# Delta-rule inversion: the identity is added by VectorE as the masked product leaves PSUM, instead of by TensorE

### What is the reference?

```python
def delta_rule_chunked(q, k, v, g, beta):
    ...
    decay = jnp.exp(jnp.where(incl, g[..., :, None] - g[..., None, :], -jnp.inf))
    k_beta = k * beta[..., None]
    lower = jnp.where(strict, jnp.einsum('...ik,...jk->...ij', k_beta, k) * decay, 0.0)
    eye = jnp.eye(CHUNK, dtype=q.dtype)
    t_inv = lax.linalg.triangular_solve(eye + lower, jnp.broadcast_to(eye, lower.shape),
                                        left_side=True, lower=True, unit_diagonal=True)
    w = t_inv @ (k_beta * jnp.exp(g)[..., None])
    u = t_inv @ (v * beta[..., None])
    attn = jnp.where(incl, jnp.einsum('...ik,...jk->...ij', q, k) * decay, 0.0)
    def step(state, xs):
        ...
        v_new = uc - wc @ state
        out = (qc * jnp.exp(gc)[..., None]) @ state + ac @ v_new
        ...
```

### What was edited?

VectorE evacuates X and adds the identity on the way, so `xs` holds X + I. The products of T and of U with it are then the new T and U themselves. ScalarE copies both out of PSUM. The identity products go, U of level 6 is computed like the others instead of by four transposes, and in the Newton step 2 I is added by VectorE. The last copy (`keep_u`) moves from VectorE to ScalarE.

```diff
             def level_t(rnd, half, l):
                 ...
                 mm.then_inc(t_ps[half], 1)
-                if l < LEVELS - 1:
-                    add_identity_product(ps_u[half], 0, ut[half], n)
-                    for x in range(n):
-                        mm = e.matmul(q(ps_u[half], x), xs[half][:, x], ut[half][:, x], start=False, stop=(x == n - 1))
-                    mm.then_inc(u_ps[half], 1)
+                for x in range(n):
+                    mm = e.matmul(q(ps_u[half], x), xs[half][:, x], ut[half][:, x], start=True, stop=True)
+                mm.then_inc(u_ps[half], 1)
             def newton_r(rnd, half):
                 ...
-                e.wait_ge(ut_ok[half], 6 * rnd + 5)
-                for x in range(n):
-                    tr = e.matmul(of4(ps_u[half])[:, x:wide(x, n)], tt[half][:, x], sh.ident_r[:, 0:wide(x, n) - x], start=True, stop=True)
-                tr.then_inc(u_ps[half], 1)
                 ...
-                e.matmul(ps_x[half][:, 0:n * P], sh.ident_r[:, 0], sh.ident_r[:, 0].unsqueeze(1).broadcast_to([P, n, P]), start=True, stop=False)
-                add_identity_product(ps_x[half], 1, tt[half], n, first=False)
+                e.matmul(ps_x[half][:, 0:n * P], sh.ident_r[:, 1], tt[half][:, 0:n].rearrange("p c n -> p (c n)"), start=True, stop=False)
             def newton_u(rnd, half):
                 ...
-                add_identity_product(ps_x[half], 0, ut[half], n)
                 for x in range(n):
-                    mm = e.matmul(q(ps_x[half], x), xs[half][:, x], ut[half][:, x], start=False, stop=(x == n - 1))
+                    mm = e.matmul(q(ps_x[half], x), xs[half][:, x], ut[half][:, x], start=True, stop=True)
 # VectorE
-            def add_t(rnd, half, l):
+            def add_to_x(rnd, half, l, unit):
                 n = len(lanes(rnd, half))
-                e.wait_ge(t_ps[half], 6 * rnd + l)
-                e.tensor_tensor(tt[half][:, 0:n], tt[half][:, 0:n].bitcast(F32), of4(ps_x[half])[:, 0:n], ALU.add).then_inc(tt_ok[half], 1)
+                e.wait_ge(x_ps[half], 7 * rnd + l)
+                e.tensor_tensor(xs[half][:, 0:n], of4(ps_x[half])[:, 0:n], unit.unsqueeze(1).broadcast_to([P, n, P]), ALU.add).then_inc(xs_ok[half], 1)
             ...
-                if k in range(K_LEVEL + 1, K_R, 2):
-                    add_t(rnd, half, (k - K_LEVEL) // 2 + 1)
+                if k in range(K_LEVEL, K_R - 1, 2):
+                    add_to_x(rnd, half, (k - K_LEVEL) // 2 + 1, sh.ident)
+                if k == K_R:
+                    add_to_x(rnd, half, LEVELS, twice[:])
             ...
-                if k == K_U:
-                    keep_u(rnd, half)
 # ScalarE
-            def copy_x(rnd, half, l):
+            def copy_t_level(rnd, half, l):
                 n = len(lanes(rnd, half))
-                e.wait_ge(x_ps[half], 7 * rnd + l)
-                e.activation(xs[half][:, 0:n], of4(ps_x[half])[:, 0:n], ACT.Copy).then_inc(xs_ok[half], 1)
+                e.wait_ge(t_ps[half], 6 * rnd + l)
+                e.activation(tt[half][:, 0:n], of4(ps_x[half])[:, 0:n], ACT.Copy).then_inc(tt_ok[half], 1)
+            def keep_u(rnd, half):
+                ...
+                e.activation(uf[:, rnd % 2, half, 0:n], of4(ps_x[half])[:, 0:n], ACT.Copy).then_inc(uf_ok[half], 1)
             ...
-                if 1 <= l < LEVELS:
-                    if (k - K_LEVEL) % 2 == 0:
-                        copy_x(rnd, half, l)
-                    elif l < LEVELS - 1:
-                        copy_u(rnd, half, l)
+                if 1 <= l < LEVELS and (k - K_LEVEL) % 2:
+                    copy_t_level(rnd, half, l)
+                    copy_u(rnd, half, l)
                 if k == K_ATT:
                     high_a(rnd, half)
+                if k == K_U:
+                    keep_u(rnd, half)
             ...
-                if k == K_R:
-                    copy_u(rnd, half, 6)
-                    copy_x(rnd, half, 7)
```

More of the change, by code:

```diff
@@ L1269, in deltanet @@
         ors = sb("d_ors", [P, 4])
+        twice = sb("d_twice", [P, P])
         ps_x = [bank(f"d_ps_x{h}") for h in range(2)]
@@ L1435, in keys_by_queries @@
                 mm.then_inc(kq_ps, 1)
-            def add_identity_product(bank, sign, of, n, first=True):
-                e.matmul(bank[:, 0:n * P], sh.ident_r[:, sign], of[:, 0:n].rearrange("p c n -> p (c n)"), start=first, stop=False)
             def first_transpose(rnd, half):
@@ L1616, in attention @@
                 e.tensor_tensor(of_dirs(att[:, half]), both, of_dirs(dec[half][:]), ALU.mult).then_inc(att_ok, 1)
[L1618 to L1623, removed]
             def invert(rnd, half, k):
@@ L1740, in _ @@
             e.memset(st[:], 0.0).then_inc(st_ok, 1)
+            e.tensor_scalar(twice[:], sh.ident, 2.0, None, ALU.mult)
             e.wait_ge(off_in, 16)
@@ L1760, in copy_t @@
                 e.activation(tt[half][:, 0:n], of4(ps_x[half])[:, 0:n], ACT.Copy).then_inc(tt_ok[half], 1)
-            def copy_x(rnd, half, l):
+            def copy_t_level(rnd, half, l):
                 n = len(lanes(rnd, half))
-                e.wait_ge(x_ps[half], 7 * rnd + l)
-                e.activation(xs[half][:, 0:n], of4(ps_x[half])[:, 0:n], ACT.Copy).then_inc(xs_ok[half], 1)
+                e.wait_ge(t_ps[half], 6 * rnd + l)
+                e.activation(tt[half][:, 0:n], of4(ps_x[half])[:, 0:n], ACT.Copy).then_inc(tt_ok[half], 1)
+            def keep_u(rnd, half):
+                n = len(lanes(rnd, half))
+                e.wait_ge(uf_ps[half], rnd + 1)
+                wait(e, y_ps, step_no(rnd - 1, 0) if rnd >= 2 else 0)
+                e.activation(uf[:, rnd % 2, half, 0:n], of4(ps_x[half])[:, 0:n], ACT.Copy).then_inc(uf_ok[half], 1)
             def copy_u(rnd, half, l):
```

### What did one profiled run look like?

One profiled execution on the slowest core, in us unless ns is written; L12 is line 12 of the kernel. 1 busy time (PEld: TensorE's weight loads), 2 busy tenths in 40 slices (PEclk: granted clock), 3 DMA queues, 4 the chain that ended last, 5 costly groups with the idle time before them and its releaser, 6 DMA issues. The chain is left out here.

```text
span 2087.5 us, 27209 instructions; the slowest of 8 cores (2067.4 to 2087.5 us)
## 1 busy us (share of the span) xinstructions
PE 1625.9 (78%) x10350; PEld 1442.1 (69%) x10350; DVE 1336.1 (64%) x2033; ACT 918.8 (44%) x1527; POOL 798.7 (38%) x541
## 2 busy tenths in 40 slices
PE   6788999995866666641888889888888696777775
PEld 3356999995855555520878878878877595766675
DVE  1643546544698888863456566556565548888886
ACT  3312554554144444471455555545543346333332
POOL 0100000000876666420555555556553332444443
PEclk9889999997888888865799999999998797888887
DMA  8653323213311111005120030030000751555552
GB/s 256 202 169 115 104 100 129 96 59 106 101 51 51 49 51 51 12 9 151 44 66 14 11 102 16 8 102 16 14 6 1 235 151 58 170 156 159 152 153 69
DMA packets 68192, 186.03 MB, mean 89 GB/s; under 512 B 10544, under 2 KB 33200, under 8 KB 64864
## 3 DMA queue, kind: packets, MB, share of 16 engines
q1 hardware_dynamic: 57696, 158.05, 24.7%
q10 hardware_dynamic: 10368, 26.25, 3.5%
HBM read 162.69 MB, written 21.58 MB: 88 GB/s over the span
## 5 line engine op out<-in xcount | busy, mean ns | idle before, releaser
L1362 POOL TENSOR_TENSOR d_am<-d_at,d_level 128x512 fp32r<-128x512 f32 (+1 forms) x224 | 257.3, 1164 | 313.9 <-PE d_ps_x L1454 181.6
L1927 POOL TENSOR_TENSOR m_w_lo<-m_raw,m_w_hi 128x1024 fp32r<-128x1024 f32 x76 | 185.4, 2455 | 252.4 <-ACT m_w_hi L1922 252.3
L1608 DVE TENSOR_TENSOR d_tt<-d_tt,d_ps_x 128x512 fp32r<-128x512 f32 (+1 forms) x192 | 123.7, 651 | 176.7 <-PE d_ps_x L1463 175.3
L624 PE MATMUL p_ps_d<-u_hi,p_w_hi 128*128 128x396 f32 (+3 forms) x640 | 198.7, 311 | 8.7 <-DVE p_w_lo L534 8.7
L624 PE MATMUL p_ps_d<-u_hi,p_w_lo 128*128 128x396 f32 (+3 forms) x640 | 197.0, 308 | 0.0
L624 PE MATMUL p_ps_d<-u_lo,p_w_hi 128*128 128x396 f32 (+3 forms) x640 | 196.4, 307 | 0.0
L1770 ACT ACTIVATE d_ut<-d_ps_u 128x512 fp32r<-128x512 f32 (+1 forms) x192 | 107.3, 570 | 185.3 <-PE d_ps_u L1468 178.5
L977 PE MATMUL l_ps_g<-l_xc,l_wg 128*128 128x512 f32 (+1 forms) x192 | 87.1, 613 | 124.9 <-ACT l_r L1112 124.9
L1765 ACT ACTIVATE d_xs<-d_ps_x 128x512 fp32r<-128x512 f32 (+1 forms) x224 | 124.8, 572 | 119.2 <-PE d_ps_x L1454 98.6
L936 POOL MEMSET l_wg<- 128x1024 f32 x1 | 1.0, 951 | 419.8 <-POOLq L151 419.8
L977 PEld LDWEIGHTS l_ps_g<-l_xc,l_wg 128*128 128x128 f32 x192 | 42.3, 228 | 167.5 <-ACT l_r L1112 137.9
(11 more groups left out here) (330 smaller groups left out, 4680.8 us busy)
## 6 DMA issues: line engine op xcount, KB each, us to landing
m_raw<-in_w_up SPq DMA_DIRECT2D x64, 512.0 KB, 3.5
p_raw<-in_w_in SPq DMA_DIRECT2D x32, 512.0 KB, 3.8
l_raw<-in_w_in SPq DMA_DIRECT2D x32, 512.0 KB, 3.6
m_raw<-in_w_down SPq DMA_DIRECT2D x32, 512.0 KB, 3.6
a_ada_w<-in_w_ada SPq DMA_DIRECT2D x14, 1024.0 KB, 8.9
m_raw<-in_w_merge SPq DMA_DIRECT2D x24, 512.0 KB, 4.9
g_ada_w<-in_w_ada SPq DMA_DIRECT2D x10, 1024.0 KB, 10.2
d_rbt<-decay_scratch SPq DMA_DIRECT2D x60, 128.0 KB, 3.9
```

Of the source, the lines that this page charges most:

```text
L624: mm = e.matmul(ps_d[no % 3][:, 0:width], wt[:, slot, k, :], u[:, k, c0:c0 + width], start=(i == 0), stop=(i == 3 * KT - 1))
L1362: e.tensor_tensor(by_two(am[half][:, l % 2], n), by_two(at[half], n), spread(level_mask[:, s:s + n // 2, l, :]), ALU.mult).then_inc(am_ok[ ...
L1608: e.tensor_tensor(tt[half][:, 0:n], tt[half][:, 0:n].bitcast(F32), of4(ps_x[half])[:, 0:n], ALU.add).then_inc(tt_ok[half], 1)
L1927: e.tensor_tensor(w.lo[:, slot], w.raw[:, slot], w.hi[:, slot].bitcast(F32), ALU.subtract).then_inc(w.lo_ok[slot], 1)
```

### How long did it take before?

| | |
|---|---|
| median of 3 runs | 2092.07 us (2088.3 to 2093.71) |
| span of the profiled execution, slowest core | 2087.5 us |
| spans of the 8 cores in it | 2067.4 to 2087.5 us, granted clock 0.882 to 0.891 |
| products of the delta-rule levels, first and last start | about 990 to 1601 us |

### What happened to the run time?

Run time went up by 2.6%.

The changed kernel took 2169.88 us (median of 4 runs, 2141.58 to 2199.82) against 2092.56 us before. In some executions one die of the chip runs at a lower clock whatever the kernel is; two of these four were such (2199.82 and 2190.62 us), and the ratio here, 1.0257 with a 95% interval of 1.0228 to 1.0286, as well as every time and ratio of a kernel further down, leaves them out. The change makes the kernel 2.6% slower, some 54 us. The profiled execution spans 2147.3 us.

The account below looks back on a forecast made before the run. TensorE, 86% busy from 1100 to 1630 us, was taken as the limit: 56 us of its work removed, less a fifth for longer waits, gains about 45 us from 2092.56 us, giving 2047 us, range 2030 to 2068.

Parts of the forecast that it names:

- 56 us of work leave TensorE: Delta-rule stage: 1.87 us less TensorE work per full half-round, counted as about 30 half-rounds, 56 us in all.
- The price of a product: TensorE, each half-round: 0.28 us for each of the seven removed 512-column identity products, from its start to the next group's.
- TensorE is the limit: From 1100 to 1630 us TensorE, busy 454 of 530 us (86%), sets the pace; gain about 45 us.
- A fifth of the 56 us: Share of the saving taken off for X leaving by VectorE at 684 ns, behind the recurrence's work, and ScalarE's copy order.
- The slower outcome: Exchanged evacuating engines add over 2 us of wait in each of 32 half-rounds, ending near 2100 us; chance of slower 0.06.
- ScalarE's two copies in a row: Where both halves update T in one substep, ScalarE copies the first's T and U before the second's T; within the fifth.

### Why was the prediction wrong?

The main cause: the change moved the evacuation of X into VectorE's in-order queue, where it stood behind the other half's exponents, and left T in ScalarE's queue behind the decays. TensorE then waited 2.13 or 2.28 us for X in ten of the 16 rounds (core 7), and after such a wait its granted clock fell from 2.4 to 1.2 GHz for 7 to 10 us. With the engines exchanged alone, and TensorE's work as before, the kernel took 1.031 of the time before. With the changed kernel's instructions only reordered in the two queues, the delta-rule stage fell from 672 to 619 us, against 618 before, and the kernel took 2093.96 and 2098.86 us against 2089.46. That explains the loss. That no gain stood against it has its own cause, the second point below.

Point by point:

- **56 us of work leave TensorE** (seven identity products and four transposes less, four U products more, in each half-round). Nearly right. By busy time times granted clock, the work of the stage fell from 506 to 458 us, by 48. The price of a product was sound.
- **TensorE is the limit, so four fifths of that work come back as time, 45 us.** Here the prediction failed first. With the work taken out and the evacuations left on their engines the kernel took 1.0003 of the time before (0.996 to 1.0046). The stage lost 42 us of work at full rate; 15 us came back as idle time, and since the granted clock fell from 0.95 to 0.90, TensorE's busy time fell by only 17 us (533 to 516). My reading, which no run shows by itself, is that an engine 86% busy that waits between its pieces of work is paced by the loop of product and evacuation as much as by its own work.
- **A fifth of the 56 us, about 11 us, goes into longer waits.** This is the step that turned the sign. The prediction saw that X would stand behind other work in VectorE's queue, but priced it by VectorE's 684 ns against ScalarE's 599 and by the totals of evacuations, 7 on VectorE and 13 on ScalarE for a half-round (by the trace ScalarE has 14, in both kernels). It did not walk through the substep where the first half's exponents come ahead of the second half's X. There the price is the exponents' 2.42 us. The idle time of TensorE in the stage rose by 42 us (85 to 127). On core 7 its waits for X before the products of T alone rose by 39 us, from 31.0 to 69.8 us between 1060 and 1760 us.
- **No term for the clock.** The sum had the clock of before for both kernels. The clock in the stage fell from 0.95 to 0.84. At 0.95 the 458 us of work would have taken 482 us; they took 545. So the loss is made up of -51 us of busy time for the work (533 to 482), +42 us idle, +63 us for the clock: +54 us. The clock is the largest term. Not all of it is the exchange of engines. Against the kernel with the work removed alone, which has the old engines and much the same TensorE work, the changed kernel has 27 us more idle time (127 for 100) and 29 us more busy time (545 for 516). The remaining fall of the clock, from 0.95 to 0.90, is there without the exchange. That the exchange's part follows from the waits is shown by the changed kernel with idle products put into the one long wait of each round: 33 us more work at full rate, and yet a ratio of 1.0183 instead of 1.0257, with a clock of 0.915. With the identity products kept as idle work in their old places, outside the waits, the ratio was 1.031.
- **The slower outcome** was named as the exchange of engines adding over 2 us of wait in each half-round, near 2100 us in all, and given 0.06. The mechanism was the right one, but its sum was not: the idle time added was 42 / 32 = 1.3 us for a half-round, less than named, and the kernel still ended further up, at 2141.58 and 2149.13 us, since the lower clock had no price there either.
- **ScalarE's two copies in a row**, T and U of one half before T of the other, were feared. They cost little: the waits of TensorE for a T of the levels are 7 us in the changed kernel. What did matter on ScalarE was a decay that waits for VectorE, with T behind it: up to 1.37 us, about once a round, once X was evacuated first on VectorE.

Left open: how much of the lower clock with the work removed alone, 0.90 for 0.95, each wait makes. The U product of that kernel uses the identity in place of X, so its inverse is unfinished; but the changed kernel with both queues reordered computes the full inverse, has much the same TensorE work (462 us at full rate for 464) and is granted 0.91, so the lower clock does not need that. The trace of the kernel with the work removed points to the waits: TensorE waits 2.16 us for VectorE's update of the state, where it waited 1.84 us before, and runs at 1.2 GHz for the next 10 us, where it was 6. No run filled or shortened these waits, so this part is not shown.

### What carries over to other kernels?

Before moving an operation to a less busy engine, walk through that engine's queue in program order and find what stands ahead of it at each turn, and what that in turn waits for. Busy totals and counts of instructions don't show it. If TensorE waits for the moved operation, put it first in the queue and put work for the next round behind it: here that order alone was worth 53 us of the stage. And when work is removed from TensorE between dependent steps, price the waits that it used to cover and the clock that the new gaps cost, not only the work.

### What did the runs show of the hardware?

- In the changed kernel each of TensorE's 14 waits of 2.0 us or more in the stage from 1000 us on (core 7; ten for X, four for the state) was followed by at least 3 us at 1.2 GHz. After the wait of 2.13 us that ends at 1290.96 it was some 10 us, after the one of 2.28 us that ends at 1335.47 some 7 us. In the kernel before, 0.50 was granted from 1248 to 1254 us around a wait of 1.84 us that ends at 1248.79. Filling such a wait with products that nobody needs kept 1.00 and made the kernel faster (1.0183 for 1.0257).
- VectorE's exponent operations, two inputs in SBUF, took 1.13 us for four in the kernel before, always (343 to 352 ns each), and up to 2.42 us in the kernel after, where their new place in time fell together with GpSimd's products of the level and of the key decay (up to 1250 ns for one). Four that GpSimd did not overlap, as at 1353.99 us, still took 1.13 us there. The Trainium skill, "SBUF — State Buffer", in the section "Who interferes with whom", says that a VectorE instruction with two SBUF inputs contends with a GpSimd instruction that reads SBUF. The trace agrees: four take 2.42 us from 1332.39 us, beside GpSimd's 1.15 us from 1332.30 and 1.66 us from 1333.41. A shift in time alone thus more than doubled the operation that X waited for.
